# GpSimd's order in the expert stage: each gather of a pair's rows ahead of two scatters of results

**Profile.** One profiled execution on the slowest core, in us unless ns is written; L12 is line 12 of the kernel. 1 busy time (PEld: TensorE's weight loads), 2 busy tenths in 40 slices (PEclk: granted clock), 3 DMA queues, 4 the chain that ended last, 5 costly groups with the idle time before them and its releaser, 6 DMA issues.

```text
span 710.3 us, 8602 instructions
## 1 busy us (share of the span) xinstructions
PE 598.9 (84%) x3512; PEld 395.9 (56%) x3512; DVE 311.9 (44%) x619; ACT 140.7 (20%) x269; POOL 145.5 (20%) x112
## 2 busy tenths in 40 slices
PE   3799999999999899899998868888887888888800
PEld 3579999888888746344553445444444444444300
DVE  1431238441604256335677537544333334333447
ACT  5333522131231233301111120000000000000012
POOL 0134624242433000010000021222222222221200
PEclk9999999999999999999999679999999989999965
DMA  7985233031130697660008669999999999999284
GB/s 281 387 306 190 50 119 117 2 119 64 55 119 5 239 391 244 224 231 30 30 30 317 276 216 422 420 420 420 420 418 420 419 420 421 421 419 405 93 300 191
DMA packets 47462, 178.87 MB, mean 252 GB/s; under 512 B 5700, under 2 KB 5748, under 8 KB 34748
## 3 DMA queue, kind: packets, MB, share of 16 engines
q1 hardware_dynamic: 39128, 156.03, 55.6%
q0 software_dynamic: 7328, 19.63, 7.8%
q10 hardware_dynamic: 964, 2.63, 1.0%
HBM read 170.37 MB, written 14.19 MB: 260 GB/s over the span
## 4 chain that ended last, share of the span: by engine, by line
PE 60%; DMA 23%; DVE 7%; issue 3%; ACT 3%; POOL 2%; SPq 1%; POOLq 0%; ACTq 0%; DVEq 0%
DMA arena_cd<-expert_in_rows,idx 16%; PE bank L945 9%; PE bank L946 9%; PE bank L1115 9%; PE bank L947 9%; PE bank L1251 6%; DMA ring<-in_w_up_e 4%; PE bank L904 3%; POOL expert_out_rows L624 2%; DVE arena_ab L1333 2%; PE bank L1231 2%; PE bank L921 2%; PE bank L1132 1%; PE bank L1223 1%; DMA ring<-expert_out_rows 1%
## 5 line engine op out<-in xcount | busy, mean ns | idle before, releaser
L1231 PE MATMUL bank<-ring,arena_ab 128*64 128x256 f32 x416 | 95.4, 382 | 4.0 <-issue 2.1
L1235 PE MATMUL bank<-ring,arena_ab 128*64 128x256 f32 x416 | 95.5, 383 | 0.0
L1231 PEld LDWEIGHTS bank<-ring,arena_ab 128*64 128x64 f32 x416 | 57.6, 140 | 49.3 <-issue 21.6
L555 POOL TENSOR_TENSOR w_lo<-ring,w_hi 128x1024 fp32r<-128x1024 f32 x25 | 61.4, 2457 | 111.7 <-ACT w_hi L701 111.7
L624 POOL DMA_INDIRECT expert_out_rows<-arena_ab,row_out x32 | 40.6, 1269 | 197.1 <-DVE arena_ab L1333 197.1
L945 PE MATMUL bank<-xn_hi,w_hi 128*128 128x320 f32 x192 | 61.2, 319 | 3.5 <-DVE xn_lo L1333 3.4
L945 PE MATMUL bank<-w_hi,xn_hi 128*128 128x512 f32 x160 | 62.9, 393 | 0.0
L947 PE MATMUL bank<-w_hi,xn_lo 128*128 128x512 f32 x160 | 62.9, 393 | 0.0
L946 PE MATMUL bank<-w_lo,xn_hi 128*128 128x512 f32 x160 | 62.6, 392 | 0.0
L1251 PE MATMUL bank<-ring,arena_ab 128*64 128x512 f32 x208 | 60.4, 710 | 1.4 <-ACT arena_ab L861 1.4
L946 PE MATMUL bank<-xn_lo,w_hi 128*128 128x320 f32 x192 | 59.9, 312 | 0.0
(11 more groups left out here) (239 smaller groups left out, 944.7 us busy)
## 6 DMA issues: line engine op xcount, KB each, us to landing
ring<-in_w_gate_e SPq DMA_DIRECT2D x26, 1024.0 KB
ring<-in_w_up_e SPq DMA_DIRECT2D x26, 1024.0 KB
ring<-in_w_down_e SPq DMA_DIRECT2D x26, 1024.0 KB
ring<-in_w_ada SPq DMA_DIRECT2D x11, 2048.0 KB
ring<-in_w_in SPq DMA_DIRECT2D x6, 2048.0 KB
arena_ab<-in_w_gate_e SPq DMA_DIRECT2D x6, 1024.0 KB
arena_ab<-in_w_up_e SPq DMA_DIRECT2D x6, 1024.0 KB
arena_ab<-in_w_down_e SPq DMA_DIRECT2D x6, 1024.0 KB
```

Source lines behind the costliest of these rows:

```text
L555: pool.tensor_tensor(as_piece(w_lo[p_ % 2], p_), piece_of(w, p_), as_piece(w_hi[p_ % 2], p_), ALU.subtract).then_inc(w_lo_ready, 1)
L1231: pe.matmul(bank[2 + p_][0:BLK, 0:DE], lhs, w_gate(s)[:, kt, :], start=(kt == 0), stop=(kt == KT - 1))
L1235: last = pe.matmul(bank[2 + p_][BLK:2 * BLK, 0:DE], lhs, w_up(s)[:, kt, :], start=(kt == 0), stop=(kt == KT - 1))
```

**Old kernel.**

| what | value |
|---|---|
| time, median of 3 | 715.12 us (713.3 to 715.34) |
| profiled execution, time / span | 712.08 / 710.3 us |
| PE busy | 598.9 us (84%) |
| DVE busy | 311.9 us (44%) |
| POOL busy | 145.5 us (20%) |
| q1 (weights) / q0 (gathers, scatters), share of 16 engines | 55.6% / 7.8% |

**Reference program.**

```python
def expert_step(acc, inp):
    w1e, w3e, w2e, ge = inp
    hid = jax.nn.silu(t @ w1e) * (t @ w3e)
    return acc + ge[:, None] * (hid @ w2e), None

acc, _ = lax.scan(expert_step, jnp.zeros_like(t), (w1, w3, w2, gates.T))
```

**Patch.** The gather of pair m+2 was issued after the scatters of experts 2m-2 and 2m-1; now it is issued ahead of them, and still waits until the pair whose buffer it takes has been transposed. The load of the second gate and the wait for the row numbers of the scatters move behind the third gather. Number and size of all transfers stay.

```diff
             for q_ in range(2):
                 gather_rows(q_, idx[:, q_:q_ + 1])
-            pool.wait_ge(mod_out[3], 16)
-            rows_back(3)
-            pool.wait_ge(row_out_ready, 1)
-            for m in range(PAIRS):
+            for m in range(PAIRS + 1):
                 if m + 2 < PAIRS:
                     pool.wait_ge(xe_mm, 2 * (m + 1))
                     gather_rows(m % 2, idx[:, m + 2:m + 3])
+                if m == 0:
+                    pool.wait_ge(mod_out[3], 16)
+                    rows_back(3)
+                    pool.wait_ge(row_out_ready, 1)
+                    continue
                 for p_ in range(2):
-                    result_rows_out(2 * m + p_, p_, row_out[:, 2 * m + p_:2 * m + p_ + 1])
+                    n = 2 * (m - 1) + p_
+                    result_rows_out(n, p_, row_out[:, n:n + 1])
```

**After the run.** Run time went up by 0.51%.

The changed kernel takes 717.95 us (717.11 to 718.88, six runs) where the one before takes 714.42 us beside it: a ratio of 1.0051, 95% interval 1.0041 to 1.0062, so about 3.6 us slower. The profiled execution after took 717.58 us with a span of 715.8 us. The two spans differ by 5.5 us; some 1.4 us of that stand already ahead of the first changed instruction (VectorE writes the row index at 411.52 us after, at 410.10 us before), and the profiled execution of before, 712.08 us, was quicker than every other run of that kernel (713.14 us and more). The difference between the two profiles is therefore some 2 us too large; the kernels are compared by the medians and ratios of their runs.

What follows compares the result with a forecast made beforehand. The prediction took the bytes of the weights' transfers, at 419 to 420 GB/s, to bound the kernel. Its -1 to -2 us and +1.2 us gave about 714.6 us, no measurable change; range 710.0 to 718.5 us.

Steps and rivals of the forecast that it cites:

- the slower way that the prediction named: VectorE's stall at the start, and scatters behind a fresh gather, let the ring's queue run short: about 5 us, 720 us; slower 0.25.
- its sum of 714.6 us: Whole kernel: -1 to -2 us and +1.2 us, so about 714.6 us, no measurable change; within 0.3%: 0.42.
- the waits for gathers would vanish and bring nothing: Expert stage: TensorE's 33.7 us of gather waits nearly vanish, but it waits for ring weights instead; the bytes are unchanged.
- the 1 to 2 us hoped for from the end of the stage: Stage end: only the 0.6 us TensorE waits for weights, perhaps 1 us of smoother draining, to be had.
- the late load costs 1.2 us for its 0.5 MB: Second gate's load, moved from 413.66 to behind the gather ending at 422.08, into the full queue: 0.5 MB, about 1.2 us.
- VectorE would stall some 5 us: Stage start: VectorE needs the second gate at 426.82 us and stalls some 5 us for its later load.
- the loads already queued would cover the stall: Stage start: some four experts' weights, about 12 MB, always stand in the queue, which should cover VectorE's stall.
- Scatters queued behind a fresh gather: Expert stage: scatters now queue behind a fresh gather and hold result buffers, helping the ring's queue run short.

**Why the prediction was wrong.**

The main cause of the 3.6 us: the change also moved the load of the second gate behind the third gather, out of a stretch in which the engines moved only 184 GB/s, this load included (413 to 420 us), into the full queue. There it slowed the weights' transfers while it was in flight, and VectorE's long wait for it stopped TensorE, so that SyncE issued no weights for 19 us. With the gathers moved and this load left in its old place the kernel took 715.06 us against 715.25 us for the kernel before, a ratio of 0.9995; with the load alone moved, 1.0159; with both, 1.0051. The measured 717.95 us lies inside the range of 710.0 to 718.5 us all the same; it got there by the slower way that the prediction named, not by its sum of 714.6 us.

- **That the waits for gathers would vanish and bring nothing, since bytes set the pace.** Right. TensorE's waits for gathers, 33.7 us before, are gone, and waits for weights stand in their place, at 417 to 420 GB/s from 460 us on (419 to 420 before). With only the gathers moved the time stayed within -0.2 and +0.1%. Of the 1 to 2 us hoped for from the end of the stage the medians show 0.2 us; the interval leaves room for 1.4 us and not for 2.
- **That the late load costs 1.2 us for its 0.5 MB.** It was priced by its bytes, and that left a cost out: while it was in flight the engines moved 341 GB/s at a full share where they had moved 420, its own bytes included, which is 2.3 us over 12 us. How much of it the kernel pays is less sure. With the late load and TensorE not held up by it, the kernel was 0.25% slower, 1.8 us (interval 0.10 to 0.41%, 0.7 to 2.9 us; 1.1 us by the medians), and 1.2 us lies within that.
- **That VectorE would stall some 5 us.** It stalled 10.33 us. Five would have needed a landing some 10 us after the issue, which is what a gather takes in the full queue; the load's two halves took 12.3 and 14.3 us, and had taken 5.1 and 5.8 us in its old place.
- **That the loads already queued would cover the stall.** This is the step that failed, and the forecast of no change with it. The depth of the queue was read from the last up weights of the stage, which take 29.14 us from issue to landing, and taken to hold always. At the start it isn't that deep: SyncE issues two experts' weights near 420 us and the next ones only as TensorE frees slots, and the last three loads ahead of the stall's hole landed after 16.4, 18.8 and 20.8 us. TensorE stood still for 12.1 us and then began at 1.2 GHz, SyncE issued nothing for 19 us, and the share fell to 0.95 between 440 and 460 us (382 GB/s, 1.9 us lost). A stall of 13.4 us made by another wait, with the load in its old place, emptied the queue further (share 0.69 there) and cost 0.73% (0.62% by the medians).
- **The way to the slower side** that the prediction named, VectorE's stall letting the queue run short, with 720 us, is the one that came, together with the slow passage of the load. By the ratios the slow passage is worth about 0.25%, and the stall the other 0.26 points of the 0.51%. The 0.51% and the 0.25% were measured against two sets of runs of the kernel before (714.42 and 715.25 us), so half and half is an estimate. Shown is that the late load costs time when it doesn't stop TensorE (interval 0.10 to 0.41%), and that a stall costs time with the load in its old place (0.52 to 0.94%). That the stall has a part in the 0.51% is read from the share between 440 and 460 us, 0.95 with it and 1.02 without; the intervals of the two ratios meet, at 0.41%. Scatters queued behind a fresh gather, the other half of that way, cost nothing that shows: they stand there in the kernel that took 715.06 us too.

One thing is beside the forecast: the moved gathers do have a worth, but only when TensorE is behind. With the late load and the old order the loss was 1.59%, with the late load and the new order 0.51%. By the traces, a gather behind two scatters reaches TensorE too late for it to catch up (216 matmuls from 480 to 520 us against 268), and the transfers lack work up to 480 us (367 GB/s from 460 us on); with the gather ahead of them they don't (417 GB/s).

**What to carry to other kernels.**

A wait that the chain shows all along a stage can be worth nothing where the transfers run at a full share throughout, as the 33.7 us of waits for gathers were here: see first whether the bytes or the wait set the pace. When an in-order engine's list is reordered, follow every instruction that moves, the single one at the loop's start too, to who waits for it and to what its queue holds at that moment; a queue that is deep late in a stage (29 us from issue to landing here) can be shallower at its start (16 to 21 us). And a load that is cheap in a gap of the transfers can cost more than its bytes once it stands among them.

**What was not expected of the hardware.**

While the second gate's load was in flight, the packets of the other queue, the weights', became slower too. The load reads two DRAM rows of 2 KB into each of 64 partitions, twice. The DMA view of 428 to 438 us, by queue (packets, MB, share of 16 engines), before:

```profile
q1 hardware_dynamic: 572, 4.15, 99.7%
q0 software_dynamic: 42, 0.05, 1.5%
```

and after:

```profile
q1 hardware_dynamic: 341, 2.41, 74.9%
q0 software_dynamic: 282, 0.82, 25.9%
```

Here q1 is the weights' queue, and q0 carries the gathers, the scatters and the second gate. The weights' queue moves 4.15 MB in a share of 99.7% before, and 2.41 MB in 74.9% after: per share 3.2 against 4.2, so its packets took about 30% more time. With gathers but not the load in that stretch (the gathers moved, the load in its old place) it moved 3.78 MB in 90.2%, 4.2 per share; with the load alone moved, 2.64 MB in 81.6%, 3.2 per share. So it is the load and not the gather that slows them. Whether that comes from 64 partitions reading the same rows was not tried.

The load itself didn't stand behind the whole queue: its second half, issued at 424.3 us, had landed at 438.57 us, when VectorE went on, while the up and down weights issued before it, at 420.67 and 421.15 us, landed after 18.8 and 21.2 us, at 439.5 and 442.4 us. The Trainium skill's page "DMA: Bandwidth & Descriptors" (section on queues, rings and completion order) says that a DMA engine goes round between the queues that have work, packet by packet; the trace agrees with that order of landing.
